# A decoder layer on eight cores: banks, norms, states and FFN squares rearranged

## The diff under test

The diff, cut to its core. The gate slots get another spacing, and each norm product is a step of its own; the Sb copy on ScalarE comes ahead of the o_h copy; sample states are updated in place and read and stored in one transfer per head; the attention banks of the second half are taken at unit 2, the dilation-16 products run half by half, with a signal "aH" after the first half; the attention sum of squares is taken after four of six early output units; FFN squares are added up by VectorE, with three matmuls behind the first MLP block.

```diff
     for pair in range(2):
         for ti in range(8):
-            go[14 * pair + ti] += [("B", 2 * pair, ti), ("B", 2 * pair + 1, ti)]
-        go[14 * pair + 2] += [("sk", 2 * pair)]
-        go[14 * pair + 4] += [("sk", 2 * pair + 1)]
-        go[14 * pair + 8] += [("samp", 2 * pair)]
-        go[14 * pair + 9] += [("samp", 2 * pair + 1)]
+            go[15 * pair + ti] += [("B", 2 * pair, ti), ("B", 2 * pair + 1, ti)]
+        go[15 * pair + 2] += [("sk", 2 * pair)]
+        go[15 * pair + 4] += [("sk", 2 * pair + 1)]
+        go[15 * pair + 8] += [("samp", 2 * pair)]
+        go[min(15 * pair + 9, 23)] += [("samp", 2 * pair + 1)]
     go[9] += [("nsq", 0)]
-    go[10] += [("norm", 0)]
-    go[11] += [("nsq", 1)]
-    go[12] += [("norm", 1)]
+    go[11] += [("norm", 0), ("on", 0, 0), ("on", 0, 1), ("nsq", 1)]
+    go[13] += [("norm", 1), ("on", 1, 0), ("on", 1, 1)]
...
-        if u in (15, 22):
-            st.append(("norm", 2 + (u == 22)))
+        if u in (15, 23):
+            st.append(("norm", 2 + (u == 23)))
+        if u in (16, 18, 24, 26):
+            st.append(("on", 2 + (u > 20), u // 2 % 2))
...
     def pe_values(e, h, i):
-        if i == 0:
-            for hf in range(2):
-                PS.take(e, ("aN", h, hf), S["araw"].at(h, hf), fixed=4 + hf)
-                PS.take(e, ("aD", h, hf), S["aln"].at(h, hf), fixed=6 + hf)
+        if i in (0, 2):
+            PS.take(e, ("aN", h, i // 2), S["araw"].at(h, i // 2), fixed=4 + i // 2)
+            PS.take(e, ("aD", h, i // 2), S["aln"].at(h, i // 2), fixed=6 + i // 2)
...
-            for n, pr in enumerate(b["pairs"]):
-                for hf in range(2):
+            for hf in range(2):
+                for n, pr in enumerate(b["pairs"]):
                     e.o.matmul(PS.f32("aN", h, hf)[:, pr:512:8], ...)
...
+                if i == NB - 1 and hf == 0:
+                    ins.then_inc(*S["full"].hit("aH", h))
...
     def pe_wout(e):
-        PS.ring = [0, 1, 2, 3, 4]
-        for dc, p in units[:5]:
+        PS.ring, PS.i = list(range(8)), 0
+        for n, (dc, p) in enumerate(units[:6]):
+            if n == 4:
+                pe_att_ssq(e)
             PS.take(e, ("wo", dc, p), S["x1"].at(dc, p))
             pe_wout_part(e, dc, p, range(8))
...
-            if p == 2 and dc:
-                pe_ffn_ssq(e, dc - 1)
-        pe_ffn_ssq(e, 15)
+    def pe_ffn_ssq(e):
+        e.wait_ge(*S["facc"].at(15))
+        for p, (c0, n) in enumerate(PARTS_OWN):
+            ps = PS.take(e, ("fss", p), S["fr"].at("ffn", "ln", p))
+            e.o.matmul(ps[:, 0:n], lhsT=onesb[:], rhs=sqb[0][:, c0:c0 + n], start=True, stop=True)...
...
     def act_recip(e, h):                  # and dve_num on VectorE, likewise
-        e.wait_ge(*S["full"].at("aO", h, NB - 1))
...
         for hf in range(2):
+            e.wait_ge(*(S["full"].at("aO", h, NB - 1) if hf else S["full"].at("aH", h)))
...
     def act_step, kind "B":
+            e.wait_ge(*S["st"].at(h, ti))
+            e.o.activation(out=Sb[:, h, :], in_=Sf[:, h, :], func=AF.Copy)...
             e.o.activation(out=o_h[h % 2][:, :, ti * 128:(ti + 1) * 128], ...)
-            e.wait_ge(*S["st"].at(h, ti))
-            e.o.activation(out=Sb[:, h, :], in_=Sf[:, h, :], func=AF.Copy)...
...
     def act_wout(e):
-                e.o.activation(out=sqb[dc % 2][:, c0:c0 + n], in_=x1T[:, dc, c0:c0 + n], func=AF.Square)...
+            e.o.activation(out=sqb[dc % 2][:], in_=x1T[:, dc, :], func=AF.Square)...
...
     def dve_samp(e, h):
-            if h or j >= 2:
-                e.wait_ge(*S[f"d_so{j % 2}"].at(*((h, j - 2) if j >= 2 else (h - 1, j + 2))))
+            e.wait_ge(*S["sgp"].at("s0", h))
-            e.o.scalar_tensor_tensor(out=Sout[j % 2][:], in0=S0[h % 2][:, j, :], ...)
+            e.o.scalar_tensor_tensor(out=S0[h % 2][:, j, :], in0=S0[h % 2][:, j, :], ...)
...
     def dve_wout(e):
+            if dc >= 2:
+                dve_ffn_acc(e, dc - 1)
+        dve_ffn_acc(e, 15)
+    def dve_ffn_acc(e, dc):
+        e.wait_ge(*S["fsq"].at(dc))
+        if dc == 1:
+            e.o.tensor_add(out=rBo[:], in0=sqb[0][:], in1=sqb[1][:])...
+        else:
+            e.wait_ge(*S["facc"].at(dc - 1))
+            e.o.tensor_add(out=sqb[0][:] if dc == 15 else rBo[:], in0=rBo[:], in1=sqb[dc % 2][:])...
...
     def sp_step, kind "samp":
-            for j in range(4):
-                e.wait_ge(*S["sout"].at(h, j))
-                e.o.dma_start(out=gs_o[j, h], in_=Sout[j % 2][:])...
+            e.wait_ge(*S["sout"].at(h, 3))
+            e.o.dma_start(out=gs_o[:, h].rearrange("j p n -> p j n"), in_=S0[h % 2][:])...
```

More of the change, by code:

```diff
@@ L486, in _build @@
     S0 = T2c.alloc("S0", [128, 4, 256], F32, 2)
-    Sout = T2c.alloc("Sout", [128, 256], F32, 2)
     S0b = T2c.alloc("S0b", [128, 4, 256], BF16, 2)
@@ L766, in pe_att_ssq @@
         for p, (c0, n) in enumerate(PARTS_PRE):
-            ps = PS.take(e, ("ass", p), S["fr"].at("ln", p))
+            ps = PS.take(e, ("ass", p), S["fr"].at("ln", p), fixed=6 + p)
             e.wait_ge(*S["ssatt"].at(7))
@@ L943, in pe_step @@
                 pe_values(e, (u - 3) // NB, (u - 3) % NB)
[L945 to L949, removed]
     def pe_wout_part(e, dc, p, acs):
@@ L970, in pe_wout @@
         for n, (dc, p) in enumerate(units):
-            if n < 5:
+            if n < 6:
                 ins = pe_wout_part(e, dc, p, range(8, 16))
@@ L976, in pe_wout @@
             ins.then_inc(*S["full"].hit("wo", dc, p))
-            if n == 0:
-                for q in range(3):
-                    PS.take(e, ("fss", q), S["fr"].at("ffn", "ln", q), fixed=5 + q)
-            if p == 2 and dc:
-                pe_ffn_ssq(e, dc - 1)
-        pe_ffn_ssq(e, 15)
+    def pe_ffn_ssq(e):
+        e.wait_ge(*S["facc"].at(15))
+        for p, (c0, n) in enumerate(PARTS_OWN):
+            ps = PS.take(e, ("fss", p), S["fr"].at("ffn", "ln", p))
+            e.o.matmul(ps[:, 0:n], lhsT=onesb[:], rhs=sqb[0][:, c0:c0 + n], start=True, stop=True).then_inc(*S["full"].hit("fss", p))
     def pe_mlp(e):
@@ L995, in pe_mlp @@
                         ins.then_inc(*S["full"].hit("up", g, fc, p))
-                if g == 0:
-                    PS.ring = list(range(8))
+                    if (g, fc) == (0, 0):
+                        pe_ffn_ssq(e)
             if gg < 7:
@@ L1034, in tensor_program @@
             pe_step(e, st)
-        pe_att_ssq(e)
         pe_wout(e)
@@ L1224, in act_step @@
             e.wait_ge(*S["full"].at("O", h, ti))
+            e.wait_ge(*S["st"].at(h, ti))
+            e.o.activation(out=Sb[:, h, :], in_=Sf[:, h, :], func=AF.Copy).then_inc(*S["Sb"].hit(h, ti))
             if ti == 0:
@@ L1231, in act_step @@
                            func=AF.Copy).then_inc(*S["oh"].hit(h, ti))
-            e.wait_ge(*S["st"].at(h, ti))
-            e.o.activation(out=Sb[:, h, :], in_=Sf[:, h, :], func=AF.Copy).then_inc(*S["Sb"].hit(h, ti))
         elif kind == "samp":
@@ L1265, in act_wout @@
         for dc in range(16):
-            for p, (c0, n) in enumerate(PARTS_OWN):
+            for p in range(3):
                 e.wait_ge(*S["x1"].at(dc, p))
-                if dc >= 2:
-                    e.wait_ge(*S["full"].at("fss", dc - 2, p))
-                e.o.activation(out=sqb[dc % 2][:, c0:c0 + n], in_=x1T[:, dc, c0:c0 + n], func=AF.Square).then_inc(*S["fsq"].hit(dc, p))
+            if dc >= 2:
+                e.wait_ge(*S["facc"].at(max(dc - 2, 1)))
+            elif dc == 0:
+                e.wait_ge(*S["full"].at("ass", 1))
+            e.o.activation(out=sqb[dc % 2][:], in_=x1T[:, dc, :], func=AF.Square).then_inc(*S["fsq"].hit(dc))
         for p, (c0, n) in enumerate(PARTS_OWN):
-            e.wait_ge(*S["full"].at("fss", 15, p))
+            e.wait_ge(*S["full"].at("fss", p))
             e.o.activation(out=rBo[:, c0:c0 + n], in_=PS.f32("fss", p)[:, 0:n], func=AF.Ln, scale=1.0 / 2048, bias=epsb[:, 0:1]).then_inc(*S["fr"].hit("ffn", "ln", p))
@@ L1327, in at2_free @@
     def at2_free(e):
-        e.wait_ge(*S["sout"].at(3, 3))
-        e.wait_ge(*S["d_so0"].at(3, 2))
-        e.wait_ge(*S["d_so1"].at(3, 3))
+        e.wait_ge(*S["d_so0"].at(2))
+        e.wait_ge(*S["d_so1"].at(3))
         e.wait_ge(*S["full"].at("sS", 3, 1))
@@ L1384, in dve_samp @@
             e.wait_ge(*S["full"].at("sS", h, j // 2))
-            if h or j >= 2:
-                e.wait_ge(*S[f"d_so{j % 2}"].at(*((h, j - 2) if j >= 2 else (h - 1, j + 2))))
+            e.wait_ge(*S["sgp"].at("s0", h))
             e.wait_ge(*S["ex"].at("last", h))
             e.wait_ge(*S[f"d_s0{h % 2}"].at(h))
-            e.o.scalar_tensor_tensor(out=Sout[j % 2][:], in0=S0[h % 2][:, j, :], scalar=blast[h][:, 8 + j:9 + j], in1=PS.f32("sS", h, j // 2)[:, j % 2 * 256:j % 2 * 256 + 256],
+            e.o.scalar_tensor_tensor(out=S0[h % 2][:, j, :], in0=S0[h % 2][:, j, :], scalar=blast[h][:, 8 + j:9 + j], in1=PS.f32("sS", h, j // 2)[:, j % 2 * 256:j % 2 * 256 + 256],
```

(33 more changed lines are left out.)

## The program it belongs to

```python
def step(S, inp):                       # gated linear attention, 4 heads, state 128 x 256
    o_inter = einsum('bhck,bhkv->bhcv', qb * exp(bb), S)
    S_new = exp(b_last)[..., None] * S + einsum('bhsk,bhsv->bhkv', kb * exp(b_last - bb), vb)
    return S_new, o_inter + o_intra
...
o, lse = strided_window_attention_prompt(aq, ak, av, dil, slopes)   # 8 heads, 3 dilations, combined
...
gla_part = rmsnorm(gla_o, gla_norm_w) * silu(gg)      # norm per head of 256
att_part = rmsnorm(att_o.reshape(B, T, ATT_WIDTH), att_out_norm_w)
x = x + concatenate([gla_part, att_part], axis=-1) @ w_out
h = rmsnorm(x, ffn_norm_w)                            # needs the sum of squares of each token
return x + square(relu(h @ w_up)) @ w_down
```

## Baseline

| what | value |
|---|---|
| time, three runs | 2248.94, 2396.26 and 2549.95 us |
| profiled execution's own time | 2246.74 us |
| span of its slowest core (of all cores) | 2245.2 us (2208.8 to 2245.2) |
| TensorE busy | 2077.9 us, 93% |
| VectorE, ScalarE, GpSimd busy | 39%, 22%, 13% |
| TensorE busy, 906 to 960, 960 to 1012, 1012 to 1070 us | 44.88, 37.70, 39.34 us |
| TensorE busy, 1070 to 1174 us (attention heads) | 93.37 us |
| TensorE busy, 1174 to 1196 us (end of attention) | 11.60 us |
| TensorE busy, 1248 to 1375 us (output projection, start of the MLP) | 126.30 us |

### One profiled run, no edit

One profiled execution on the slowest core, in us unless ns is written; L12 is line 12 of the kernel. 1 busy time (PEld: TensorE's weight loads), 2 busy tenths in 40 slices (PEclk: granted clock), 3 DMA queues, 4 the chain that ended last, 5 costly groups with the idle time before them and its releaser, 6 DMA issues.

```text
span 2245.2 us, 35796 instructions; the slowest of 8 cores (2208.8 to 2245.2 us)
## 1 busy us (share of the span) xinstructions
PE 2077.9 (93%) x13449; PEld 1257.7 (56%) x13449; DVE 875.2 (39%) x1348; ACT 498.5 (22%) x914; POOL 289.0 (13%) x318
## 2 busy tenths in 40 slices
PE   6989979998699999976888999999999999999997
PEld 2554434443256444545765666666666666666666
DVE  5153453255567332334543123333333333333336
ACT  3222211224223100454551120101010101011114
POOL 0000001000004010024555520000000000000000
PEclk9999989999799999988998999999999999999999
DMA  9977739637435976524415664424343434343403
GB/s 235 216 187 218 199 85 155 113 51 182 123 72 92 152 120 141 119 65 155 137 65 108 165 105 95 90 61 89 63 85 66 85 67 80 71 80 71 76 20 153
DMA packets 103242, 253.36 MB, mean 113 GB/s; under 512 B 42273, under 2 KB 50353, under 8 KB 95122
## 3 DMA queue, kind: packets, MB, share of 16 engines
q0 software_dynamic: 29040, 136.39, 35.5%
q1 hardware_dynamic: 73746, 114.62, 16.4%
q10 hardware_dynamic: 288, 0.05, 0.0%
HBM read 348.78 MB, written 38.63 MB: 173 GB/s over the span
## 4 chain that ended last, share of the span: by engine, by line
PE 76%; DMA 9%; DVE 5%; issue 4%; ACT 2%; SPq 2%; POOL 1%; DVEq 0%; ACTq 0%; POOLq 0%
PE ps L994 20%; PE ps L1018 20%; PE ps L614 13%; PE ps L622 9%; PE ps L961 4%; DMA xc_n<-xT 3%; PE ps L904 2%; DMA Kt_u<-ck 2%; DMA xs_x<-xo 2%; PE ps L750 1%; PE ps L834 1%; PE ps L726 1%; DMA vscr<-vt_p 1%; DMA xres_o<-xo 1%; POOL ptl_a L1341 1%
## 5 line engine op out<-in xcount | busy, mean ns | idle before, releaser
L1018 PE MATMUL ps<-HT_m,wd_m 128*128 128x348 bf16 (+3 forms) x3072 | 453.7, 310 | 0.3 <-ACT HT_m L1286 0.3
L994 PE MATMUL ps<-A_n,wu_m 128*128 128x348 bf16 (+1 forms) x3072 | 452.7, 310 | 0.0
L994 PEld LDWEIGHTS ps<-A_n,wu_m 128*128 128x128 bf16 x3072 | 300.2, 98 | 151.3 <-issue 0.2
L1018 PEld LDWEIGHTS ps<-HT_m,wd_m 128*128 128x128 bf16 x3072 | 299.9, 98 | 151.6 <-issue 0.6
L1667 DVE TENSOR_TENSOR x1T_o<-x1T_o,ps 128x348 f32<-128x348 f32 (+3 forms) x384 | 195.9, 515 | 238.6 <-PE ps L1018 238.6
L614 PE MATMUL ps<-A_n,Wt_n 128*128 128x348 bf16 (+2 forms) x1536 | 274.9, 338 | 0.0
L1286 ACT ACTIVATE HT_m<-rl_o 128x348 bf16<-128x348 f32 (+1 forms) x192 | 94.4, 492 | 751.5 <-DVE rl_o L1647 751.5
L1647 DVE SCALAR_TENSOR_TENSOR rl_o<-ps,rBo_n 128x348 f32<-128x348 f32 (+1 forms) x192 | 99.6, 519 | 353.9 <-PE ps L994 353.9
L622 PE MATMUL ps<-Wt_n,A_n 128*128 128x512 bf16 (+1 forms) x1008 | 230.5, 387 | 4.6 <-DMA Wt_n<-wflat 2.7
L614 PEld LDWEIGHTS ps<-A_n,Wt_n 128*128 128x128 bf16 x1536 | 151.9, 101 | 109.7 <-issue 12.5
L622 PEld LDWEIGHTS ps<-Wt_n,A_n 128*128 128x128 bf16 (+1 forms) x1008 | 97.3, 99 | 125.3 <-issue 17.7
(11 more groups left out here) (232 smaller groups left out, 1864.3 us busy)
## 6 DMA issues: line engine op xcount, KB each, us to landing
wu_m<-wu_flat POOLq DMA_DIRECT2D x16, 2048.0 KB, 13.1
wd_m<-w_down POOLq DMA_DIRECT2D x16, 2048.0 KB, 25.7
Wt_n<-wflat POOLq DMA_DIRECT2D x26, 1024.0 KB, 15.5
xc_n<-xT SPq DMA_DIRECT2D x48, 512.0 KB, 6.1
Kt_u<-ck POOLq DMA_DIRECT2D x36, 256.0 KB, 6.4
Vt_u<-cv POOLq DMA_DIRECT2D x36, 256.0 KB, 7.2
xt_x<-xr POOLq DMA_DIRECT2D x11, 768.0 KB, 16.0
xres_o<-xo SPq DMA_DIRECT2D x16, 520.0 KB, 4.7
```

The source lines that it names most:

```text
L994: ins = e.o.matmul(ps[:, 0:n], lhsT=ub[:, kc, fc * 128:(fc + 1) * 128], rhs=A[:, kc, c0:c0 + n], start=kc == 0, stop=kc == 15)
L1018: ins = e.o.matmul(ps[:, 0:n], lhsT=wd[g % 2][:, fc, dc * 128:(dc + 1) * 128], rhs=HT[g % 2][:, fc, c0:c0 + n], start=f8 == 0, stop=f8 == 7)
```

## Timing with the edit

Run time went down by 1.0%.

The changed kernel is 1.0% faster: the ratio of its times to those of before is 0.9899, 95% interval 0.9871 to 0.9927, which is 16 to 29 us of 2,250 us. (In some executions one die runs at a lower clock, so the ratio and all the traces are of undisturbed ones; the medians of all 14 runs each are 2233.57 us after and 2251.9 us before.) The profiled execution took 2235.55 us, with a span of 2234.0 us on its slowest core, number 3.

What follows compares the result with a forecast made beforehand. TensorE, busy 93% of the span, was taken as the bound. Terms 12 + 4 + 3 + 6 + 1 + 7 = 33 us led from 2246.7 to about 2214 us, range 2192 to 2243.

Steps and rivals of the forecast that it cites:

- States in place: Start of attention: in-place sample-state updates remove VectorE's wait for stores from the Sout buffers, saving TensorE 12 us.
- Products of the norms in pieces: Norms beside attention: splitting GpSimd's two products stops them delaying its mask, a 6.6 us wait; 4 us taken back.
- Halves: Attention heads: first half finished early, second-half banks taken two products later, cutting 10.2 us of waits for copies; about 6 us.
- FFN squares: Output projection: 0.44 us of TensorE after each of 16 blocks goes, 7.0 us, for three matmuls at the end.
- First norm of the gate slots, ahead of attention, a slot later: Gate slots: having the first norm one slot later should save some 3 us.
- the second pair of heads, starting a slot later, would serialise ahead of attention: Strongest counter-case: both sample updates in the last slot, about 45 us of moved waits against 33 gained, giving 2259 us.
- End of attention: Wait for attention's summed squares, 6.5 us, filled with early output products that filled later waits before; 1 us.

## Review

### Why the prediction came out nearly right, and where it was off

Forecast were 33 us less, 2214 us, within 2%; measured are 1.0% less, some 23 us by the ratio (2224 us) and 21.7 us by the stages of the traces. So the forecast of a change within 2% and its range held, but the gain is two thirds of what was forecast, and the terms of the sum missed in different ways. The main cause of the gain is two things, each run alone: the sample states updated in place, 8.4 us in attention (174.7 to 166.3 us), and the squares of the FFN norm added up by VectorE, 6.9 us (in the output projection and the rest, 1070.2 to 1063.3 us). They are 15 of the 22 us.

**States in place: forecast 12 us, measured 8.4.** The step was that VectorE waits for stores to leave two buffers, and that TensorE pays for it twice at the start of attention, 6.2 and 5.9 us. The mechanism is right: with only this changed, the two waits went from 12.1 to 1.8 us on core 0. The size was off because 1.8 us of waits stayed, and because a new wait took part of the gain on five of the eight cores: attention came early to the keys of head 1, and head 0 took 20.1 to 28.3 us, depending on when they landed (30.5 us before, in the mean). The keys were asked for about 11 us earlier, but took 13 to 18 us to land and not 4 to 6 us. The forecast added up waits of the old trace as if nothing stood behind them.

**Products of the norms in pieces: forecast 4 us gained, measured 3 us lost. This is the step that failed.** The two norms that fall into attention each give GpSimd two products, and the forecast took 4 us of a 6.6 us wait for GpSimd as saved, since a mask would now slip between them. In the changed kernel the waits for GpSimd's masks in heads 0 to 2 rose from 7.9 to 12.8 us, and heads 1 and 2 went from 55.0 to 56.6 us. With the two norms put back whole in the changed kernel, these heads took 53.4 us. Two things were left out. The first of these two norms is split too, and there the pieces cost 1.8 us of waits. And the change moves the second norm one unit later at the same time. With the products in pieces and that norm left where it was, TensorE's waits around it were 3.8 us, against 7.1 with whole products, so the saving of 3.3 us that the forecast meant is there (heads 1 and 2: 51.7 us). With the norm late and whole they were 6.4 us (52.0 us for the heads), with it late and in pieces, as in the change, 7.4 us. Late and in pieces, the last product comes behind the unit where VectorE copies out a head's sums, and GpSimd, in order, holds back its masks; this last link is read from the time lines and was not run by itself. The forecast read who waited for whom, but not in what order the two helpers would meet the moved steps.

**Halves: forecast 6 us, measured 2 to 2.6.** Finishing and copying the first half of a head's sums early was to shrink the wait for the copies, 10.2 us in six, by more than half. In heads 3 to 7 it did, from 8.6 to 1.2 us, but short waits for VectorE's masks, the logarithm and GpSimd's masks came in its place, and all waits together fell from 10.6 to 7.1 us. Undoing the halves in the changed kernel cost 2.6 us in attention, 2.0 of them in these heads. The step that failed is that the forecast priced one wait without the one that would end next.

**FFN squares: forecast 7 us, measured 6.9.** 48 matmuls leave TensorE, which had no gap here, so their time counts in full, and the 15 additions of 1.2 us on VectorE stay hidden: the three matmuls of ones had no gap ahead of them. That the numbers agree so closely is partly luck. The 16 times 0.44 us did not take off the three matmuls that stay (0.44 us), the stretch behind the projection got 1.5 us shorter, which the forecast had not counted (TensorE had waited there for the last squares), and one core of that run lost 3.7 us to a wait for VectorE's residual sums.

**First norm of the gate slots, ahead of attention, a slot later: forecast 3 us, measured 2.5** for the gate slots as a whole (93.7 to 91.2 us). Only the traces show it; no run had it alone. This agreement is partly luck too. On core 0, before and then after, TensorE's longest wait in the gate slots was:

```profile
PE ps L712 <- ACT sqb_n L1076: 5.6, 1, 5.6
```

```profile
PE ps L674 <- ACT Sb_r L1221: 4.8, 1, 4.8
```

The wait for the norm's squares fell from 5.6 to 1.0 us, more than was forecast, but the wait for ScalarE's copy of the running state (Sb) rose from 1.4 to 4.8 us, at the start of the second pair of heads, and that for ScalarE's transposed sample keys fell from 6.5 to 5.0 us. The prediction feared that the second pair of heads, starting a slot later, would serialise ahead of attention, at 45 us for which it named no row. What the traces show of it is at most this wait of 4.8 us, and the gate slots got shorter. **End of attention: forecast 1 us.** The squares alone leave the projection at 130.1 us where the whole change has 127.5, or at 129.4 without the core that waited, so the bank ring and the early units may be worth 2 us; they were not run alone. The reason given, that the products moved ahead had filled later waits, holds on every core: the wait of 6.5 us for attention's summed squares became 1.3 to 1.5 us, and those for the normalised attention output rose from some 3 to 9 us, so that TensorE sat idle for 10.3 to 10.6 us in this stretch, nearly as before (10.4 to 11.7).

With the measured sizes the sum is 8.4 + 6.9 + 2.6 + 2.5 + 2.6 less 3.3 for the norms, 19.7 of 21.7 us. The other 2 us aren't assigned. Head 0 alone moves by that much with the keys: it took 22.9 us with the states alone and 21.5 us in the changed kernel.

The clock belongs to the account. The stretches of core 0, head 0, then heads 1 and 2, before and after (columns: stretch, length, busy us of TensorE, its weight loads, VectorE, ScalarE, GpSimd, granted TensorE clock, DMA share, GB/s):

```profile
1000.60:1030.80 30.20, 18.11 (x170) 15.13 (x169) 6.49 (x11) 10.69 (x17) 8.52 (x8) 0.72 0.90 238
1030.80:1066.80 36.00, 21.25 (x171) 17.53 (x169) 17.34 (x13) 17.23 (x28) 21.65 (x12) 0.80 0.30 100
1066.80:1085.20 18.40, 16.83 (x160) 14.16 (x158) 8.79 (x10) 10.05 (x16) 11.03 (x7) 0.84 0.44 138
```

```profile
968.80:988.80 20.00, 18.42 (x170) 15.26 (x169) 7.45 (x12) 10.60 (x17) 8.43 (x7) 0.83 1.06 291
988.80:1020.30 31.50, 21.60 (x172) 17.06 (x169) 11.07 (x11) 16.77 (x28) 15.28 (x9) 0.78 0.49 158
1020.30:1046.30 26.00, 18.43 (x160) 15.34 (x157) 15.03 (x14) 10.65 (x18) 17.02 (x10) 0.74 0.29 98
```

In head 0 the idle time fell by 10.5 us, and the clock rose from 0.72 to 0.83. In head 2 the new waits did the reverse: the clock fell from 0.84 to 0.74, and 160 matmuls kept TensorE busy for 18.43 us, not 16.83. Over heads 1 and 2 the time at the lower level of the clock (1.2 GHz, not 2.4) is 22.2 us before and 26.5 us after in the mean of the cores, but 19.2 us with the norms whole, and the idle time 16.3, 16.6 and 14.9 us. So a part of what a wait costs there is paid in the matmuls after it. The Trainium skill, "TensorE: Matmul & The Clock Gate", section "What's actually happening", says that the gate has these two levels and that activity releases it. The traces agree.

### What to carry to other kernels

A wait taken away gives at most the distance to the wait behind it: here waits of 12.1 us gave 8.4, and a wait cut from 8.6 to 1.2 us gave 2. Work taken off an engine that has no gap came back nearly in full, 6.9 of 7 us. Two rearrangements of one step are not priced one by one: here splitting the norms' products and moving one norm each gained some 1.5 us, and together they lost 3. Before a step of a helper engine is moved or split, write down what stands ahead of it on every in-order engine that it passes, above all at a border where another chain (copies out of PSUM) queues too. And where the slowest of eight cores varies by tens of us, cut all the cores' traces by stage and compare means: that showed 3 us that the time of the whole kernel did not.

### What the runs showed of the hardware that was not expected

VectorE's additions slow GpSimd beside them. GpSimd's product for the FFN norm, the same instruction on the same data, in the kernel before and in the changed one:

```profile
L1846 POOL TENSOR_SCALAR A_n<-x1T_o,nw_c 128x348 bf16<-128x348 f32 (+1 forms) x48 | 54.8, 1148 | 41.7 <-DVE x1T_o L1634 40.2 <-PE ps L948 1.2
```

```profile
L1850 POOL TENSOR_SCALAR A_n<-x1T_o,nw_c 128x348 bf16<-128x348 f32 (+1 forms) x48 | 64.1, 1343 | 26.6 <-DVE x1T_o L1628 26.4
```

With only the FFN squares moved it is 1339 ns, with only the states moved 1146 ns. Moving the squares also made ScalarE's pieces larger, so the single instructions have to tell: in the changed kernel the 31 products of core 0 that no addition overlaps take 1146 ns in the mean and at most 1160 ns, and the 17 that one overlaps take 1702 ns. So it is the additions: 15 of 1.2 us cost GpSimd 9 us. It cost no time here that the traces show, since GpSimd had room. The Trainium skill, "GPSIMD Engine Reference", section "Specifications", says that GpSimd shares its SBUF interfaces with VectorE and that VectorE instructions with two SBUF inputs contend. The additions have two such inputs, and the trace agrees.
